# Holding back the splitting of coming weights while the last token tile runs through the ends of three sub-layers

**Profiler page.** One profiled execution on the slowest core, in us unless ns is written; L12 is line 12 of the kernel. 1 busy time (PEld: TensorE's weight loads), 2 busy tenths in 40 slices (PEclk: granted clock), 3 DMA queues, 4 the chain that ended last, 5 costly groups with the idle time before them and its releaser, 6 DMA issues.

```text
span 2514.7 us, 34853 instructions
## 1 busy us (share of the span) xinstructions
PE 2418.3 (96%) x13166; PEld 2033.5 (81%) x13166; DVE 1678.3 (67%) x2618; ACT 1079.9 (43%) x1850; POOL 390.8 (16%) x431
## 2 busy tenths in 40 slices
PE   6899999989999999999979999999999999999998
PEld 5678988779979888887648888889888888777997
DVE  6957987858995776777865565566565566356554
ACT  4566545566554212236744322224322225344543
POOL 1101101111111101105850110100100110001101
PEclk9999999999999999999989999999999999999999
DMA  8765895647783554543212463442353444322662
GB/s 322 248 174 188 306 322 201 220 117 247 262 278 115 184 191 173 191 153 93 68 34 84 135 197 120 164 171 94 128 203 125 155 170 114 120 90 77 194 201 93
DMA packets 135880, 422.57 MB, mean 168 GB/s; under 512 B 28448, under 2 KB 32672, under 8 KB 135712
## 3 DMA queue, kind: packets, MB, share of 16 engines
q1 hardware_dynamic: 135152, 418.55, 49.7%
q10 hardware_dynamic: 560, 1.79, 0.2%
HBM read 419.17 MB, written 1.11 MB: 167 GB/s over the span
## 4 chain that ended last, share of the span: by engine, by line
PE 66%; DVE 2%; ACT 1%; POOL 1%; issue 0%; POOLq 0%; DVEq 0%; ACTq 0%
PE ps L1141 20%; PE ps L1142 20%; PE ps L1143 20%; PE ps L1336 2%; PE ps L1324 1%; POOL ap L2208 1%; PE ps L1241 1%; PE ps L1293 1%; PE ps L1304 1%; DVE ps L2033 0%; PE ps L1359 0%; PE ps L1348 0%; ACT F L1458 0%; DVE sl L1687 0%; DVE hL L1776 0%
## 5 line engine op out<-in xcount | busy, mean ns | idle before, releaser
L1399 ACT ACTIVATE sh<-raw 128x1024 fp32r<-128x1024 f32 x534 | 551.6, 1043 | 907.1 <-PE ps L1143 880.2
L1141 PE MATMUL ps<-hH,sh 128*128 128x256 f32 (+1 forms) x2560 | 839.3, 328 | 3.7 <-DVE hL L1776 2.7
L1142 PE MATMUL ps<-hL,sh 128*128 128x256 f32 (+1 forms) x2560 | 834.5, 326 | 0.0
L1143 PE MATMUL ps<-hH,sl 128*128 128x256 f32 (+1 forms) x2560 | 834.5, 326 | 0.0
L1687 DVE TENSOR_TENSOR sl<-raw,sh 128x1024 fp32r<-128x1024 f32 x534 | 639.7, 1218 | 102.2 <-ACT sh L1399 101.9
L1141 PEld LDWEIGHTS ps<-hH,sh 128*128 128x128 f32 x2560 | 481.5, 188 | 55.5 <-issue 8.0
L1142 PEld LDWEIGHTS ps<-hL,sh 128*128 128x128 f32 x2560 | 480.7, 188 | 49.2 <-issue 1.7
L1143 PEld LDWEIGHTS ps<-hH,sl 128*128 128x128 f32 x2560 | 481.3, 188 | 48.2
L1701 DVE CUSTOM_DVE_ANT_0 mjunk<-raw,cB,V 128x1024 bf16<-128x1024 f32 x384 | 499.2, 1300 | 28.4 <-DMA C<-in_cst 8.4
L2181 POOL TENSOR_TENSOR uLl<-F,uHh 128x256 fp32r<-128x256 f32 (+1 forms) x132 | 168.1, 1274 | 1175.7 <-ACT uHh L1576 1068.0
L1141 PE MATMUL ps<-sh,uHh 128*128 128x512 f32 x792 | 311.8, 394 | 2.5 <-DVE sl L1687 2.5
(11 more groups left out here) (164 smaller groups left out, 2038.4 us busy)
## 6 DMA issues: line engine op xcount, KB each, us to landing
raw<-in_w SPq DMA_DIRECT2D x752, 512.0 KB, 4.7
G<-gates SPq DMA_DIRECT2D x14, 512.0 KB, 6.7
raw<-in_w SPq DMA_DIRECT2D x16, 256.0 KB, 4.5
cB<-in_rpb SPq DMA_DIRECT2D x64, 64.0 KB, 2.6
raw<-in_w SPq DMA_DIRECT2D x4, 492.0 KB, 5.9
S<-in_rows SPq DMA_DIRECT2D x6, 256.0 KB, 3.2
X<-in_x ACTq DMA_DIRECT2D x1, 1024.0 KB, 11.9
X<-in_ctx SPq DMA_DIRECT2D x1, 1024.0 KB, 6.0
```

The lines of the kernel that those rows point to most:

```text
L1141: self.e.matmul(out, lh, rh, start=start, stop=False)
L1142: self.e.matmul(out, lh, rl, start=False, stop=False)
L1143: return self.e.matmul(out, ll, rh, start=False, stop=stop)
L1399: self.e.activation(self.m["sh"][k % SPL][:, 0:w], self.m["raw"][r % RAW][:, 0:w], ACT.Copy).then_inc(self.sems["w_hi"], 1)
```

**Old kernel.**

- time, median of 3 (lowest to highest): 2520.38 us (2516.61 to 2524.2)
- the profiled execution's own time / its span: 2516.55 us / 2514.7 us
- TensorE (PE) busy: 2418.3 us, 96%
- VectorE (DVE) busy: 1678.3 us, 67%
- ScalarE (ACT) busy: 1079.9 us, 43%
- GpSimd (POOL) busy: 390.8 us, 16%
- mean granted TensorE clock: 0.988 of full speed
- L1399, upper parts (ACT), full width: 534 of 1043 ns
- L1687, lower parts (DVE), full width: 534 of 1218 ns

**Computes.**

```python
for l in range(DEPTH):                      # DEPTH = 2
    mod = c_act @ w_ada[l] + b_ada[l]
    sh_m, sc_m, gt_m, sh_f, sc_f, gt_f = jnp.split(mod[:, None, :], 6, axis=-1)
    h = rms_norm(x, g_pre_mix[l]) * (1.0 + sc_m) + sh_m
    y = token_mixer(h, w_in[l], ..., w_out[l], cos, sin)        # ends in  o @ w_out
    x = x + gt_m * rms_norm(y, g_post_mix[l])
    h = rms_norm(x, g_pre_ffn[l]) * (1.0 + sc_f) + sh_f
    y = conv_glu_ffn(h, w_up_act[l], w_up_lin[l], w_conv[l], b_conv[l], w_down[l])   # ends in  (...) @ w_down
    x = x + gt_f * rms_norm(y, g_post_ffn[l])
```

**Change tried.** A step "hold" stops the early placing of uppers until it is lifted; what a multiplying step itself needs is still placed. A step "ready" lets n more through at its own place, and "lowers" flushes the waiting lowers there. Holds begin in the last tile of a mixer's end (both layers) and in the last tile of the first feed-forward's second half, and end behind the first warm matmuls of the next sub-layer. In `gate_half` the first tile's `hsplit` (`second_parts`) now comes ahead of gate2 of the last tile, everywhere.

```diff
@@ norm_tile(..., held=False)
         self.rms_close(st, 2)
         if early:
             self.second_parts()
+        if held:
+            self.add("lowers")
+            self.add("ready", n=1)
         ys = [self.place("S", j) if wide else self.next("PT", 2) for j in range(2)]
         self.add("scale", t=t, st=st, ys=ys, xs=[self.xs(t, 0), self.xs(t, 1)])
@@ down
             for i, t in enumerate(tiles):
+                if i and lead and half:
+                    self.add("hold", on=True)
+                    self.add("ready", n=1)
                 for u, (ks, n) in enumerate(taken):
...
                 if i and lead:
                     self.first_parts()
                     self.second_parts()
+                    if half:
+                        self.add("ready", n=2)
                 done(t, half, banks[i])
@@ gate_half(..., held=False)
         self.first_parts()
         self.rms_close(st2[t], 2)
+        self.second_parts()
+        if held and t:
+            self.add("ready", n=1)
         for j in range(2):
...
-        self.norm_tile(hid, t, AB, 0, st, early=True)
+        self.norm_tile(hid, t, AB, 0, st, early=True, held=held and t)
@@ mixer
                 self.warm(8 if l else 34)
+                self.add("hold", on=False)
...
                     part(kp, half, taken[(kp, half)], [i], i == 1, banks[half][i] if kp == 3 else None)
-                self.gate_half(i, half, banks[half][i], gid, AB, hid, st2)
+                    if i and not half and kp == 2:
+                        self.add("hold", on=True)
+                self.gate_half(i, half, banks[half][i], gid, AB, hid, st2, True)
@@ ffn1
         self.warm(14)
+        self.add("hold", on=False)
         self.finish_norms()
         self.warm(5)
...
         self.down(("w_down", l), ("u1", fid), KF, 0, [0, 1],
-                  lambda t, half, b: self.gate_half(t, half, b, gid, AB, hid, st2), lead=l == 0)
+                  lambda t, half, b: self.gate_half(t, half, b, gid, AB, hid, st2, l == 0), lead=l == 0)
@@ finish
+        held, more = False, 0
         for s in self.steps:
             real = "unit" in s and s["kind"] != "place"
+            if s["kind"] == "hold":
+                held, more = s["on"], 0
+                continue
+            if s["kind"] == "ready":
+                more += s["n"]
+            if s["kind"] == "lowers":
+                out += lower
+                lower = []
+                continue
...
-            if "unit" in s or "upto" in s:
+            if "unit" in s or "upto" in s or s["kind"] == "ready":
+                if s["kind"] == "ready":
+                    s["upto"] = len(self.units)
                 top = max(top, s["upto"] if "upto" in s else s["unit"] + 1)
                 while n < (len(self.units) if real else min(top, len(self.units))):
                     split, w, job = self.kinds[n]
                     if split and len(order) >= SPL and order[-SPL] not in used:
                         break
+                    if split and held and not (real and n <= s["unit"]):
+                        if not more:
+                            break
+                        more -= 1
...
+            if s["kind"] == "ready":
+                continue
```

More of the change, by code:

```diff
@@ L207, in xs, with norm_tile @@
         return ("x", t, h, self.x_at[(t, h)])
-    def norm_tile(self, hid, t, AB, s, st=None, wide=False, lag=0, early=False):
+    def norm_tile(self, hid, t, AB, s, st=None, wide=False, lag=0, early=False, held=False):
         if st is None:
@@ L310, in products, with gate_half @@
         return [b for _, b in got]
-    def gate_half(self, t, half, b, gid, AB, hid, st2):
+    def gate_half(self, t, half, b, gid, AB, hid, st2, held=False):
         if half == 0:
```

**Forecast.** The prediction took TensorE, 96% busy, to bound the kernel and summed 0.9 + 0.9 + 1 + 0 = 2.8 us won off 2520.38. It forecast 2517.5 us, 8 times in 10 between 2512 and 2523 us.

**Effect.** New time over old: 1.0063, so slower.

The change made the kernel slower: 2537.72 us median of 6 runs (2528.16 to 2540.89), against 2519.53 us of 6 runs before (2514.39 to 2525.0). The ratio is 1.0063, 95% interval 1.0045 to 1.0082.

The account below looks back on a forecast made before the run.

Parts of the forecast that it names:

- Step 1: Whole kernel: TensorE, 96% busy, bounds it; the change can only win back its short waits at three places.
- The adverse case that I named: Behind each of the three places: held units starve the products by about 2.5 us each, time 2525 us; no own chance.
- Step 2: First mixer's end: gate2 at about the old time; hL's lower splits no longer ahead of VectorE's scale, 0.9 us won.
- Step 3: Second mixer's end: the same 0.9 us won, and perhaps 1 us on average from a spared slow stretch behind the wait.
- Step 4: First feed-forward's end: the 1.91 us wait moves from hL to sl; nothing won, from +0.5 to -1 us.
- Step 5: Whole kernel: the sum of the terms, 2.8 us won, 0.1% of 2520.38, which gives 2517.5 us.

**Why the prediction was wrong.**

**The main cause.** The slowdown, 2537.72 against 2519.53 us, ratio 1.0063 (1.0045 to 1.0082), comes from a side effect of the new "ready" step in the planning loop. A weight unit is split into an upper part on ScalarE and a lower part on VectorE, and the planner's limit `top`, a running maximum, says up to which unit a step may let uppers through. The ready step raises `top` to all units, and `top` never falls again. From then on the steps that place modulation units (weights that VectorE multiplies itself) also let uppers of later units through. With that limit raised in the old kernel and nothing else changed, the kernel took 2537.88 us, ratio 1.0072 (1.0056 to 1.0088). With the whole change kept, but the limit left alone ("the holds alone" from here on), it took 2518.7 us, ratio 0.9992 (0.9978 to 1.0005).

**How the raised limit costs time.** With the limit raised only in the second layer's feed-forward the kernel took 2533.32 us against 2520.79 us, 12.5 us more. An upper that comes one step early pulls its lower along, so that in a round of the loop two lowers stand ahead of F, VectorE's gated product, and none behind it. VectorE has no time to spare in this loop: before, a round with two modulation products took 6.04 us without a gap, while the round's 48 matmuls at 113.3 ns need 5.44 us; shorter rounds of 3.51 us between them let it catch up, and TensorE waited 3.4 us for lowers in the whole feed-forward. After, VectorE idles 0.94 us in the round for ScalarE, which has to wait for F, the round takes 7.08 us, the loop 130.4 us for 120.7 us, and TensorE waits 12.0 us for lowers. Setting only the lowers apart again took the second feed-forward from 13.0 us slower to 1.5 us faster than before, one profile each, and the kernel from 12.5 us above the kernel before to 4.7 us above it, in the times; between these two kernels only VectorE's order differs. In the first feed-forward the same bunching and the same 0.94 us of idle time stood in rounds of 5.75 us with one modulation product, and TensorE, whose 48 matmuls took 5.65 us in that profile, did not wait for a lower. The two modulation products on VectorE, 1.28 us each, follow without a wait of their own, but stand behind the waiting instruction. The Trainium skill, "PSUM — Partial Sum Buffer", section "Engine vs sequencer instructions", calls the queues of ScalarE and VectorE strict FIFO; the trace agrees, with this 0.94 us.

**Step 1, "the change can only win back its short waits at three places": wrong, and the step that failed.** I read the hold and ready steps as acting where they stand. The line `top = max(top, ...)` was in the diff's context and I did not follow its value behind the ready step. My sum had no term for the loops of the feed-forwards; the second one cost 11.6 us. The adverse case that I named, 2525 us from held units that starve the products behind each place, was the wrong one as well: with the holds alone nothing was lost.

**Step 2, the first mixer's end, 0.9 us won because the split of hL no longer stands ahead of the scale on VectorE: mis-sized.** That the early split eats the two microseconds which the held uppers free was nearly right: gate2 (the addition to x) came 5.45 us behind the start of the first tile's transposes, before 5.10 us. From gate2 to the scale it took 3.65 us, before 4.14 us, so 0.5 us were won there and not 0.9. The scale now waited for GpSimd's reciprocal root, and one GpSimd instruction ahead of it had taken 1.04 instead of 0.22 us beside the lower that the change flushes into this chain. No run took only that lower away, so its part is not tested. TensorE's wait fell from 2.79 to 2.66 us and the stage gained 0.1 us; with the holds alone the wait was 2.13 us and the gain 0.7 us.

**Step 3, the second mixer's end, 0.9 us and 1 us of clock: the number came out, in part by luck.** The wait fell from 3.74 to 2.72 us and the eight transposes took 1.06 instead of 1.88 us, 1.8 us for the stage. But from gate2 to the scale 0.5 us were won here too (3.65 for 4.14 us, with 1.03 instead of 0.22 us on GpSimd); the other half came from gate2, 5.58 us behind the start of the transposes, before 6.05 us. With the holds alone the gain of the stage was 1.4 us, and there the transposes still took 1.58 us, so the part of the slow stretch is not assured.

**Step 4, the first feed-forward's end, the wait moves from hL to sl and nothing is won: right in kind.** The wait for hL, 1.91 us, went, and one of 2.38 us for the third unit's lower came, which I had put at 2.2 us. The stage cost 0.3 us with the holds alone and 1.8 us in the kernel after.

**Step 5, 2.8 us won in all.** 2520.38 less 2.8 is 2517.6 us, not 2517.5. The holds and the early split without the raised limit gave 2.1 us between the medians, and the interval of that ratio (0.9978 to 1.0005) includes no change at all.

**What to carry to other kernels.**

In a planner that merges steps by a running state (a limit, a pointer, a counter), a step added in one place can reorder all that follows: compare the whole order of instructions on each engine before and after, not only around the edit. Where two in-order engines hand work to and fro, what one of them has to do between giving and getting back is what hides the other's time. Bunching it on one side of the exchange added idle time here, 0.94 us in a round, though no instruction was added. What this costs depends on the room in that round: in one loop, full with 6.04 us of work to 5.44 us of matmuls, it cost some 12 us; in another, with one product less, it brought no wait in the profiles at hand.

**What the runs showed of the hardware.**

TensorE issued the same 128x256 matmuls at one of two even paces. The windows of the first feed-forward's loop show it: window, length, PE busy (number of matmuls), granted clock, DMA share, GB/s, for the kernel before, after, and with the holds alone:

```profile
225.00:325.00 100.00, 100.00 (x885) 1.00 0.88 304
```

```profile
225.00:325.00 100.00, 100.00 (x851) 1.00 0.80 272
```

```profile
225.00:325.00 100.00, 100.00 (x852) 1.00 0.84 295
```

At the same full clock, 2.4 GHz, and with no wait in it, the loop issued a matmul every 113.3 ns before and every 117.8 ns in the other two. In the kernel after this makes 4.6 us in the first feed-forward, 0.9 us in the second and 2.3 us in the last one, 7.8 of the 22.4 us between the two profiled spans. The slow pace is not the change's cost in the timed runs: the kernel with the holds alone had it in the first and the last of these stretches of its profile and was still not slower in the medians (2518.7 against 2520.79 us). Nor does the order of instructions set it: of the two kernels with the limit raised in the second feed-forward only, both with every engine's order of before up to there, one ran the first feed-forward's loop at 113.3 ns and the other at 117.8 ns. The first of them changed its pace within the execution, and began the second feed-forward at 117.8 ns. That the pace also differs between executions of one kernel is likely but was not shown, and what sets it stays open. The Trainium skill, "TensorE: Matmul & The Clock Gate", section "Back-to-back issue gap", gives 262 cycles for 256 columns, an estimate of 109 ns at 2.4 GHz; the trace lies above it, at 113.3 or 117.8 ns.

A small GpSimd instruction on 128x1 elements in the chain of the last tile took 0.22 us in the kernel before, where VectorE had no lower beside it. In the kernel after it took 1.04 us at the first mixer's end and 1.03 us at the second's, till just behind the end of a lower of 1.22 us that VectorE ran meanwhile (207.48 to 208.52 us, the lower 207.22 to 208.44). The kernel with the holds alone shows the same two durations. No run took the lower away alone, so this is seen side by side and not shown as a cause.
